# Layer 1's gates with all groups normed before the products, the next stage's squares and root some slots earlier, attention's transposes one unit later

## What was changed

A function `raw(l, gi)` says which groups go unnormed into the gate's product: all but group 0 as before in layer 0, none in layer 1. So in layer 1:

- `norm_tail` gives groups 1 and 2 their eight ap steps; `gate_steps` puts two into each of slots 2 to 5 for group 1 and of slots 9 to 12 for group 2;
- `blocks8` has no cp, the gate no sz, and sg reads PSUM and writes ad for every group.

The next stage's squares go two into each of slots 5 to 8, nm and rs into slot 11, the ap pairs into slots 12, 13, 13 and 14. In attention tr comes one unit later, which also moves the cut at the fourth tile's transpose by one unit.

```diff
+def raw(l, gi):
+
+    return l == 0 and gi > 0
...
-    if not (ph.startswith("fn") or ph.startswith("pn") and gi):
+    if not (ph.startswith("fn") or ph.startswith("pn") and raw(int(ph[2]), gi)):
...
-    for i in range(len(units) + 3):
+    for i in range(len(units) + 4):
...
-        if i >= 3 and units[i - 3][1] == 3:
-            out.append(([("tr", st, units[i - 3][0])], 1024))
+        if i >= 4 and units[i - 4][1] == 3:
+            out.append(([("tr", st, units[i - 4][0])], 1024))
...
-        if kind == "wx" or gi:
+        if kind == "wx" or raw(tag[0], gi):
             out.append(("cp", st, ph, gi, dc))
...
-        if ch[2]:
+        if raw(l, ch[2]):
             slots[i].append(("sz",) + ch)
...
+    for gi, tail in enumerate(tails, 1):
+        for i, step in enumerate(t for t in unslot(tail) if t[0] == "ap"):
+            slots[(2 if gi == 1 else 9) + i // 2].append(step)
...
-            gates[4 + c].append(("sq", 1, "n0", 0, c))
+            gates[5 + c // 2].append(("sq", 1, "n0", 0, c))
         for i, slot in enumerate(norm_tail(1, "n0", 0)):
-            gates[(13, 14, 15, 15, 16)[i]] += slot
+            gates[(11, 12, 13, 13, 14)[i]] += slot
...
-                        if gi:
+                        if raw(l, gi):
                             copied(st, "pn%d" % l, gi, kc)
...
-                r = adr[(AD[pg] - 1) % 3] if s[3] else ad_slot(pg)
+                r = adr[(AD[pg] - 1) % 3] if raw(s[2], s[3]) else ad_slot(pg)
...
-                if s[3]:
+                if raw(s[2], s[3]):
                     act.wait_ge(ev[b], use)
                     act.activation(r[:], r[:], AF.Sigmoid).then_inc(sgs, 1)
...
-                if gi:
+                if raw(l, gi):
                     dve.wait_ge(sgs, SG[("sg",) + s[1:]])
```

## The program it belongs to

```python
def rms_norm(x, g):
    y = x * rsqrt(mean(x * x, axis=-1) + EPS)
    return y * g

for i in range(2):
    n = rms_norm(h, g_mix[i])
    h = h + (attention_mixer(n, ...) if i == 0 else gmlp_mixer(n, ...))
    n = rms_norm(h, g_ffn[i])
    h = h + square(relu(n @ ffn_w1[i])) @ ffn_w2[i]
    gate = sigmoid(rms_norm(h, g_ple[i]) @ ple_w_gate[i])     # 1024 x 1024
    h = h + gate * (p[i] @ ple_w_proj[i])                     # 256 x 1024
```

## Where the time went without the edit

| | before |
|---|---|
| median of 3 runs | 2015.65 us (2014.02 to 2016.72) |
| the profiled execution | 2014.72 us |
| its span on the slowest core | 2013.0 us (2008.5 to 2013.1 over the cores) |
| TensorE busy with matmuls | 1934.8 us, 96% |
| VectorE, ScalarE, GpSimd busy | 869.8, 758.3, 299.7 us |
| mean granted TensorE clock | 0.988 |
| stage 0, layer 1's gate | 909 to 946 us |
| last gate | 1966 us to the end |

### Profiler output for the unedited kernel

One profiled execution on the slowest core, in us unless ns is written; L12 is line 12 of the kernel. 1 busy time (PEld: TensorE's weight loads), 2 busy tenths in 40 slices (PEclk: granted clock), 3 DMA queues, 4 the chain that ended last, 5 costly groups with the idle time before them and its releaser, 6 DMA issues.

```text
span 2013.0 us, 34892 instructions; the slowest of 8 cores (2008.5 to 2013.1 us)
## 1 busy us (share of the span) xinstructions
PE 1934.8 (96%) x11764; PEld 997.0 (50%) x11764; DVE 869.8 (43%) x1732; ACT 758.3 (38%) x1541; POOL 299.7 (15%) x353
## 2 busy tenths in 40 slices
PE   6899999999999999998889999999999999999998
PEld 2554444446554444443455455545555545555544
DVE  2554421385562233117454443127756621343226
ACT  4774421263332333114676442115543322332113
POOL 2111102230001200113302110113100012000110
PEclk9899999999999999999999999999999999999999
DMA  8715573344434543428732455321653324434312
GB/s 190 131 28 100 99 126 65 57 74 79 79 65 74 100 79 69 84 53 219 122 59 39 80 99 106 63 48 34 121 111 64 64 53 79 84 63 72 66 22 95
DMA packets 40435, 166.78 MB, mean 83 GB/s; under 512 B 6328, under 2 KB 10936, under 8 KB 28728
## 3 DMA queue, kind: packets, MB, share of 16 engines
q0 software_dynamic: 23936, 137.44, 39.6%
q1 hardware_dynamic: 16328, 27.12, 4.4%
HBM read 290.96 MB, written 11.80 MB: 150 GB/s over the span
## 4 chain that ended last, share of the span: by engine, by line
PE 87%; DVE 5%; issue 3%; ACT 3%; DMA 1%; POOL 0%; DVEq 0%; SPq 0%; ACTq 0%; POOLq 0%
PE pb L1163 23%; PE pb L1174 23%; PE pb L1243 9%; PE pb L1221 8%; PE pb L1213 8%; PE pb L1199 4%; PE pb L1048 3%; PE pb L1153 3%; DVE nT L1462 1%; PE pb L1083 1%; PE pb L1075 1%; PE pb L1232 1%; DVE ad L1584 1%; PE pb L1185 1%; PE pb L1097 1%
## 5 line engine op out<-in xcount | busy, mean ns | idle before, releaser
L1163 PE MATMUL pb<-nT,wr 128*128 128x512 bf16 (+1 forms) x2560 | 480.5, 347 | 2.5 <-ACT rstd L1334 1.8
L1174 PE MATMUL pb<-arena,wr 128*128 128x512 bf16 (+1 forms) x2560 | 471.9, 347 | 0.0
L1174 PEld LDWEIGHTS pb<-arena,wr 128*128 128x128 bf16 x2560 | 229.1, 98 | 241.6
L1163 PEld LDWEIGHTS pb<-nT,wr 128*128 128x128 bf16 x2560 | 227.9, 98 | 238.7 <-issue 3.2
L1546 DVE TENSOR_TENSOR arena<-ad 128x512 bf16<-128x512 f32 x320 | 198.8, 639 | 302.8 <-ACT ad L1393 302.8
L1393 ACT ACTIVATE ad<-pb 128x512 f32<-128x512 f32 x320 | 163.5, 531 | 280.7 <-PE pb L1163 279.3
L1327 ACT ACTIVATE nT<-hT,cn_t 128x512 bf16<-128x512 f32 (+1 forms) x144 | 92.3, 647 | 351.6 <-DVE hT L1557 176.0
L1555 DVE TENSOR_TENSOR tp<-pb,rstd 128x512 f32<-128x512 f32 (+1 forms) x80 | 48.9, 611 | 340.8 <-PE pb L1174 340.6
L1221 PE MATMUL pb<-nT,wr 128*128 128x512 bf16 (+1 forms) x960 | 191.9, 347 | 0.0
L1213 PE MATMUL pb<-wr,nT 128*128 128x384 bf16 x1088 | 181.8, 330 | 3.0 <-ACT arena L1414 2.5
L1243 PE MATMUL pb<-arena,wr 128*128 128x512 bf16 (+1 forms) x960 | 178.8, 349 | 2.5 <-DVE tp L1632 2.1
(11 more groups left out here) (162 smaller groups left out, 1757.0 us busy)
## 6 DMA issues: line engine op xcount, KB each, us to landing
wr<-w POOLq DMA_DIRECT2D x72, 1024.0 KB, 10.1
wr<-w_v POOLq DMA_DIRECT2D x16, 768.0 KB, 8.4
wr<-w_u POOLq DMA_DIRECT2D x16, 768.0 KB, 8.0
wr<-w_x POOLq DMA_DIRECT2D x16, 768.0 KB, 7.7
yT<-hT SPq DMA_DIRECT2D x34, 256.0 KB, 2.2
hT<-xT SPq DMA_DIRECT2D x32, 256.0 KB, 4.9
wr<-w_g POOLq DMA_DIRECT2D x8, 1024.0 KB, 10.1
wr<-w_q POOLq DMA_DIRECT2D x4, 1024.0 KB, 14.3
```

Source lines behind the costliest of these rows:

```text
L1163: ins = pe.matmul(out[:, 0:n], w[:, kc, f % 4 * 128:(f % 4 + 1) * 128], nT[:, kc, t0:t0 + n], start=(kc == 0), stop=(kc == 7))
L1174: ins = pe.matmul(out[:, 0:n], w[:, f, :], hidg[gi][:, f, :], start=(i == 0), stop=(i == 31))
```

## Forecast, written ahead of the run

TensorE's matmuls were taken to bound the kernel, busy 1934.8 of 2013 us, so only its waits and lower clock could be won. Gains of 4.5 + 1.2 + 0.3 = 6.0 us gave 2009.6 us, range 2004.8 to 2014.2.

## Timing with the edit

Change in run time: -0.33%.

| | before | after |
|---|---|---|
| median of the runs taken together | 2016.72 us | 2008.65 us |
| ratio, after to before | | 0.9967, 95% interval 0.9956 to 0.9979 |
| the profiled execution | 2014.72 us | 2008.52 us |
| its span on the slowest core (range over the cores) | 2013.0 us (2008.5 to 2013.1) | 2007.5 us (2000.9 to 2007.5) |

The medians count every run, the ratio only the fast ones, in which no die ran long at a lower clock; it is a gain of 6.6 us (4.2 to 8.9 by its interval). 2009.6 us was forecast, 6.0 less than before, in a range of 2004.8 to 2014.2. In the changed kernel every line above 60 that the text before names has moved down by 8: L1199 is L1207, L1048 is L1056, L1462 is L1470, L1596 is L1604. So it is in the experiments' rows, but for e1 and e4, which count as before, and for GpSimd in e8 to e10 (2 more).

The account below looks back on a forecast made before the run.

Parts of the forecast that it names:

- attention: Transposes one unit later in both stages: 1.2 us of gain, between -1 and 3.6.
- the boundary: From stage 0's layer-1 gate to stage 1's first V product: 4.5 us of gain.
- So most of its wait stays: In attention, a moved transpose still takes the bank of the product just before the last, keeping most of its wait.
- the copy's wait: In attention, the output projection's 1.37 us wait for the copy behind the transpose was to remain.
- The unit that moves ahead: In attention, the stretch without other work gets one unit longer; that unit's 1.1 us moves ahead of the copy wait.
- The ninth product: In the gate ending stage 0, TensorE waits 0.9 us for the eighth normed chunk, 0.1 us by itself.
- the last gate: Layer 1's gate at the kernel's end: 0.8 us gained, 0.5 lost waiting at the ninth product, net 0.3 us gain.
- The sum: The sum's matmul, end of slot 11, waits about 2.6 us for GpSimd's additions, which alternate with VectorE's adds at 1.8 us.
- The banks: Around stage 0's last up-projection TensorE waits 0.9 us, then 0.85 us, for banks; the second K job waits 1.1 us.
- the rival "it falls again": At the boundary K runs at half clock again: gain there 4.5 - 2.1, total 3.9 us, 2011.8 us; chance 0.28.
- My border for it: TensorE's clock falls after a wait of 3.63 us but not after one of 2.13 us.
- What rode along: Stores of y and loads of x behind layer 1's shifted adds: priced at nothing, at most 2 us.

Follow-up runs that it names:

- e1: The kernel before with only attention's transposes moved one unit later; ratio to the kernel before 0.9976.
- e4: The kernel before with only the next stage's squares and root moved to the changed kernel's slots; ratio to the kernel before 1.0004.
- e8: The changed kernel with GpSimd's first square of stage 1's group 1 held until group 0's last norm multiply; ratio to the kernel before 0.9963.
- e10: As e9, with the next stage's squares two to a slot in slots 6 to 9 instead of 5 to 8; ratio to the kernel before 0.9980.
- e2: The changed kernel with attention's transposes put back where they were, so only the gates changed; ratio to the kernel before 0.9990.
- e5: The changed kernel with the next stage's squares one a slot in slots 3 to 10; ratio to the kernel before 0.9970.
- e9: The changed kernel with the next stage's root and norm multiplies one slot later, plus the GpSimd wait of e8; ratio to the kernel before 0.9961.

## Looking back

### Why the forecast came out as it did

The gain was 6.6 us (4.2 to 8.9) where 6.0 was forecast. That it is so near is partly luck: two of the three terms were off in opposite directions, attention 3.0 instead of 1.2, the boundary 3.3 instead of 4.5. By the ratios the transposes alone are worth 4.8 us (2.4 to 7.1) and the gates alone 2.0 (-0.2 to 4.4), the reverse of the forecast's weights. Point by point.

**Attention** was mis-sized, and the step that failed is "So most of its wait stays". On core 1 the transposes' own four waits, 0.27 to 0.47 us, shrank to one of 0.17. In the filled stretch the 2.13 us wait went, and one of 1.65 us behind VectorE's add to hT, which I had not listed, with it. The argument that a transpose's bank mate stays the same looked at the transposes alone; at attention's end the last product's bank mate changed, and there the wait was. In stage 0 the copy's wait stayed as I said, but the fall of the clock behind it went. The unit that moves ahead cancels, as the forecast had it, with 0.8 to 0.9 us for 1.1. What it had no term for is the clock around 1036 us, some 1.2 us. That the 4 us hang on the transposes' place alone is shown by e1 and e2.

**The ninth product**: 0.9 us forecast, 0.94 measured, and e10 shows the split I had assumed, 0.75 of it the first addition's (0.76). In the last gate the wait there is 0.21 us where I had 0.5. At the end, from the last gate's first product to the last add, core 1 took 44.60 us before and takes 44.36 now: 0.2 us gained, 0.3 forecast.

**The sum**: 2.6 us forecast, 1.89 measured. The size was near by luck. By the forecast's own figures, six additions 1.8 us apart from 928.5, the last would end at 938.7 and not 938.1, and the wait be 3.1 us. And the reason was wrong: the engines take turns, so additions come at 1.8 us each. They come 1.57 us apart, and e5 shows that crowding doesn't decide; the norm multiplies do, through the sigmoids.

**The banks**: I had TensorE wait 0.9 us for the bank of multiply 12 ahead of the last up-projection and 0.85 us behind it for product 15's. The first was an error of mine in reading the rotation: that up-projection doesn't wait. All of the wait, 2.09 us, is at product 15's. The second K job waits 1.42 where I had 1.1, and e8 says why it is more: 0.5 us of the 1.42 is GpSimd's squares beside the last norm multiplies. I had named these squares and priced them at nothing because their input comes at about 950; it comes there, and so beside the norm multiplies of 951.9, a neighbour I had not looked for.

**The clock**: the rival "it falls again" happened on five of eight cores, for a part of K: V starts 45.8 to 46.4 us behind the gate's start on the three cores without a fall, 46.2 and 46.5 on two with one, and 47.7 to 48.2 on the other three. Without a fall the boundary gains 4.1 us (core 4: 49.84 to 45.75), close to the 4.5; with a long one 1.8 (core 1: 49.98 to 48.16), close to the 2.4 of that rival (its own terms, 3.45 - 1.1, make it 2.15). My border for it, no fall after 2.13 us and a fall after 3.63, doesn't hold (e2's two cores). The time of the kernel is that of the slowest core, so such a fall counts in full when it strikes that one. The 4.5 itself rests on the same thing: K starts later in the forecast too (949.75 for 949.31), and gains by running at full clock with its input there.

**What rode along** cost what I said: nothing. In the 25 us behind the V product none of TensorE's waits on core 1 ends on a load; the first is 1.43 us behind ScalarE's ad, and is so in the kernel before too.

### What to carry to other kernels

Removing work from a late engine and pulling other work ahead in its queue can be worthless or harmful each by itself and pay together: look at what frees each bank or buffer after the move, and stand the pulled work behind it. A wait's releaser need not be its cause: follow the chain back (sum, addition, square, sigmoid, add) to the first engine that is late without waiting, and test by loosening one link. Where two engines were seen to hinder each other, look for each neighbour in time of a moved instruction, also those from the next stage that only a load holds back, and compare all cores before believing a microsecond.

### What the runs showed of the hardware

The granted clock fell or didn't fall around the same pause: 2.13 us in e2 (0.50 on core 2, 1.00 on core 3), 2.09 and 1.42 us in the changed kernel (core 1 and core 4), and 3.48 us in the kernel before, where it stayed at 1.00 on six of eight cores (around 1040 us). It also fell where pauses were short but frequent, in e9 around waits of 0.20, 0.29 and 1.69 us on core 1:

```profile
948.00:950.00 2.00, 0.69 (x2) 0.10 (x1) 1.90 (x4) 0.00 (x0) 0.00 (x0) 1.00 0.69 253
950.00:952.00 2.00, 1.25 (x3) 0.32 (x4) 1.90 (x4) 0.00 (x0) 0.68 (x1) 0.60 0.59 171
```

Seven of e9's eight cores had a fall there, against five after, which may be why it gained less than its waits; that was only argued. The Trainium skill (TensorE: Matmul & The Clock Gate, Part 1: The HAM clock gate) says that the watch on activity runs freely and isn't set by when the kernel's work begins; cores that differ after equal pauses agree with that. No run here could steer it.
